# Storing the sample attention's result before w_out and the folded query weights are reloaded

**Profile.** The page is one execution under the profiler, slowest core; times in us unless marked ns, Lnnn a source line. Parts: engine busy times, 40 slices in busy tenths (PEclk is TensorE's granted clock), DMA queues, the critical chain, the costliest instruction groups (busy, mean ns, idle before and its releaser), DMA issues.

```text
span 3155.8 us, 27034 instructions
## 1 busy us (share of the span) xinstructions
PE 2579.4 (82%) x6462; PEld 1122.8 (36%) x6462; DVE 2366.1 (75%) x5111; ACT 1308.1 (41%) x3614; POOL 1221.1 (39%) x1320
## 2 busy tenths in 40 slices
PE   7999845887698778978897879777977798778987
PEld 5444433332243233323342334233423343333321
DVE  3478654597778777877787878887887788787964
ACT  2243312335533454346333643364436443454333
POOL 0113221353336333543354335433453445334542
PEclk9999967999899989998899899999999899989999
DMA  9456679899999999999999999999999999999998
GB/s 364 182 193 237 229 289 366 336 365 414 421 421 413 421 415 421 409 421 410 411 416 421 412 421 414 421 408 421 414 421 414 417 412 418 411 407 420 416 413 371
DMA packets 182220, 1215.20 MB, mean 385 GB/s; under 512 B 19576, under 2 KB 20088, under 8 KB 43688
## 3 DMA queue, kind: packets, MB, share of 16 engines
q0 software_dynamic: 154368, 1124.14, 87.3%
q1 hardware_dynamic: 27696, 89.34, 7.4%
HBM read 1191.68 MB, written 21.91 MB: 385 GB/s over the span
## 4 chain that ended last, share of the span: by engine, by line
PE 39%; DMA 33%; DVE 16%; ACT 5%; issue 4%; POOL 3%; DVEq 0%; SPq 0%; ACTq 0%; POOLq 0%; PEldq 0%
DMA big<-in_wuv,idx 20%; PE Y L1183 18%; DMA slot<-in_wuv,idx 9%; PE S L825 6%; PE S L1111 5%; DVE big L1997 5%; PE S L1087 4%; DVE work L2018 3%; DMA sam<-in_wuv,idx 2%; DVE slot L1997 2%; POOL big L731 1%; DMA sam_dram<-sam 1%; ACT diag L1469 1%; PE S L894 1%; DVE qpw L1808 1%
## 5 line engine op out<-in xcount | busy, mean ns | idle before, releaser
L1183 PE MATMUL Y<-big,diag 128*128 128x512 f32 (+1 forms) x1876 | 968.9, 646 | 238.9 <-ACT diag L1469 229.1
L731 POOL DMA_INDIRECT big<-in_wuv,idx x627 | 608.3, 970 | 1091.8 <-PE Y L1183 488.7
L1997 DVE CUSTOM_DVE_ANT_0 big<-S,big 128x1024 f32<-128x1024 f32 x627 | 766.3, 1224 | 292.9 <-DMA big<-in_wuv,idx 261.7
L1447 ACT ACTIVATE gel<-dots 128x1 f32<-128x1 f32 x1072 | 216.4, 202 | 1532.8 <-DVE dots L1997 1525.0
L1183 PEld LDWEIGHTS Y<-big,diag 128*128 128x128 f32 (+1 forms) x1876 | 349.0, 198 | 767.7 <-issue 754.3
L1183 PE MATMUL Y<-slot,diag 128*128 128x512 f32 (+1 forms) x944 | 480.6, 634 | 139.5 <-ACT diag L1469 135.7
L1997 DVE CUSTOM_DVE_ANT_0 slot<-S,slot 128x1024 f32<-128x1024 f32 x302 | 369.7, 1224 | 159.2 <-DMA slot<-in_wuv,idx 144.8
L731 POOL DMA_INDIRECT slot<-in_wuv,idx x302 | 294.2, 974 | 438.2 <-PE Y L1183 218.8
L1469 ACT ACTIVATE diag<-ident,amp 128x128 f32<-128x128 f32 x770 | 309.1, 401 | 25.2
L1183 PEld LDWEIGHTS Y<-slot,diag 128*128 128x128 f32 (+1 forms) x944 | 172.4, 195 | 399.7 <-issue 394.1
L1111 PE MATMUL S<-big,work 128*128 128x512 f32 x576 | 280.1, 596 | 0.0
(11 more groups left out here) (272 smaller groups left out, 2385.5 us busy)
## 6 DMA issues: line engine op xcount, KB each, us to landing
big<-in_wuv,idx POOLq DMA_INDIRECT x627, 10.1
big<-in_w_in SPq DMA_DIRECT2D x8, 1024.0 KB, 13.1
big<-in_wqT SPq DMA_DIRECT2D x4, 2048.0 KB, 21.5
route_dram<-big SPq DMA_DIRECT2D x4, 2048.0 KB, 11.1
big<-route_dram SPq DMA_DIRECT2D x4, 2048.0 KB, 20.4
slot<-in_wuv,idx POOLq DMA_INDIRECT x302, 10.4
work<-in_x SPq DMA_DIRECT2D x9, 512.0 KB, 7.9
big<-in_xT SPq DMA_DIRECT2D x8, 512.0 KB, 6.6
```

The costliest lines, as they stand in the source:

```text
L731: pool.indirect_dma_start(ring(i), None, wuv, bass.IndirectOffsetOnAxis(ap=idx[t % 2][:, k:k + 1], axis=0)).then_inc(row_landed[s], 16)
L1183: mm = pe.matmul(Y[0:w, m * 512:(m + 1) * 512], diag[:, d * P:d * P + w], v_row(t, k)[:, m * 512:(m + 1) * 512], start=(k == 0), stop=(k = ...
L1447: act.activation(gel[:, s:s + 1], dots[:, s:s + 1], ACT.Gelu).then_inc(act_own, 1)
L1997: dot = dve.tensor_tensor_reduce(out=u_row(t, k), in0=H[:, :], in1=u_row(t, k), scale=1.0, scalar=0.0, op0=ALU.mult, op1=ALU.add, accum_ou ...
```

**Old kernel.**

- median of 3 runs: 3159.26 us (3158.47 to 3159.86)
- the profiled execution's own time: 3157.6 us
- its span in the profile: 3155.8 us
- granted TensorE clock, mean: 0.935
- TensorE busy: 2579.4 us (82%)
- VectorE busy: 2366.1 us (75%)
- ScalarE busy: 1308.1 us (41%)
- GpSimd busy: 1221.1 us (39%)
- DMA, mean over the span: 385 GB/s, 1215.20 MB

**Task.**

```python
def hybrid_layer(x, pos, pool_prev, past_k, past_v, lam, ...):
    h = rmsnorm(x, norm1_g)
    q, k, v, p = jnp.split(h @ w_in, [ATT_WIDTH, 2 * ATT_WIDTH, 3 * ATT_WIDTH], axis=-1)
    ...
    att = attn_blocks(q, k, v, pos, lam)                 # prompt group: 1040 positions
    ...
    att = diff_attn(q, k_all, v_all, pos, ...)           # sample group: 8 sequences x 4 tokens over a paged cache
    att = rmsnorm(att, subln_g) * (1.0 - lam_init)
    pool_y, pool_new = pool_mix(p, pool_prev, pos, w_pool, b_pool, pool_scale)
    x = x + jnp.concatenate([att.reshape(B, T, ATT_WIDTH), pool_y], axis=-1) @ w_out
    x = x + peer(rmsnorm(x, norm2_g), w_query, sub_keys, w_u, w_v)

def blk(xb):                                             # inside peer, for 128 tokens
    q = (xb @ w_query).reshape(PEER_BLOCK, PEER_HEADS, 2, PEER_HALF)
    s = jnp.einsum('thcd,hcnd->thcn', q, sub_keys)
    ...                                                  # top 16 of 16 x 16 pairs of keys, for each of 8 heads
    a = jax.nn.gelu(jnp.einsum('td,thkd->thk', xb, w_u[eidx])) * gate
    return jnp.einsum('thk,thkd->td', a, w_v[eidx])
```

**Change tried.** In `sample_load` on SyncE's queue, the wait for the sample attention's result, the store of the result with the wait for its landing, and the two signals that follow go ahead of the four loads of the folded query weights. The load of w_out comes right behind the signals, and then the four loads with their waits. The transfers, their sizes and their buffers are the same.

```diff
@@ -647,17 +647,17 @@
                 a_load(1)
                 for i in range(KVBUF, 2 * SEQS):
                     kv_load(i)
+                sp.wait_ge(sam_store, n(sam_store))
+                sp.dma_start(sam_dram, sam_o).then_inc(stored, 16)
+                sp.wait_ge(stored, n(stored, 16))
+                sp.sem_inc(sam_over, 1)
+                sp.sem_inc(y_stored, 1)
+                sp.dma_start(w_out_sb, w_out.rearrange("(c p) n -> p c n", p=P)).then_inc(wo_in, 16)
                 sp.wait_ge(samq_used, n(samq_used))
                 for h in range(4):
                     sp.wait_ge(row_free[h], UP_USES[h])
                 for q in range(4):
                     sp.dma_start(big2[:, 4096 * q:4096 * (q + 1)], route_dram[q]).then_inc(route_in, 16)
-                sp.wait_ge(sam_store, n(sam_store))
-                sp.dma_start(w_out_sb, w_out.rearrange("(c p) n -> p c n", p=P)).then_inc(wo_in, 16)
-                sp.dma_start(sam_dram, sam_o).then_inc(stored, 16)
-                sp.wait_ge(stored, n(stored, 16))
-                sp.sem_inc(sam_over, 1)
-                sp.sem_inc(y_stored, 1)
```

**Outcome.** About level: a run takes 0.13% more time than it did.

| | before | after |
|---|---|---|
| median of the timed runs | 3158.66 us | 3161.60 us |
| lowest to highest | 3149.96 to 3163.91 | 3158.89 to 3165.59 |
| profiled execution, its span | 3155.8 us | 3162.4 us |
| ratio after / before | | 1.0013, interval 1.0007 to 1.0019 |

A forecast was written before the change was run, and what follows sets the result against it. The kernel was taken to be held up by the store's transfer waiting behind others. Removing 22 us of wait, less about 8 us of early transfer and some 3 us of new waits, gave 11 us net: 3148 us, range 3139 to 3158.

The forecast's parts named there:

- The wait of 26 us for the store's landing: SyncE's 26.1 us wait before ScalarE's next tile: with the store first, 3 to 6 us, removing some 22 us.
- The query weights lose their head start: From 503 to 524 us, gathers fill only about 12 of 21 us, so about 8 us of transfer become idle time.
- Idle time of 5 us in 550 to 560 us and 5 us in 600 to 620 us: Idle DMA time before the change, 5 us in each of these two stretches, that the backlog of loads can fill.
- New waits for rows and for x: Gathered rows and the tile's x, queued behind the 12 MB of weights, cost some 3 us of new waits.
- 22 less 8 less 3 is 11 us net: Sum: 22 us of wait removed, about 8 us of early transfer lost, some 3 us of new waits; 11 us net.
- From 710 us on the DMA engines are at nine tenths or more in every slice: From about 710 us on the DMA engines are nearly full, so a shift gained before that is kept.
- The strongest way to the other side: Weights take over half the DMA time, gathers starve, x and weights come late: 22 us and 6 more lost, 3165 us.

**Why the prediction was wrong: it added up waits where the DMA engines were the limit.**

The prediction was 3148 us (3139 to 3158), 11 us faster; the kernel became about 4 us slower, 3161.6 us against 3158.7 us.

**The main cause.** Between the sample attention and the next tile's projection the DMA engines are the limit, and the change gives them no less to do. It fills one hole in their work and makes another. Before, 8.39 MB of query weights were issued at 503 us, into a time when the gathers left the engines room; after, they were issued from 529 us, when the engines are full. In 500 to 530 us the engines moved 6.2 MB instead of 11.6 MB (197 GB/s for 20 us and 229 for 10, against 369 and 427): 5.4 MB, or 13 us at the steady 0.416 MB/us, lost. In 550 to 570 us, where the engines had run partly dry because ScalarE waited for the store, they moved 8.5 MB instead of 5.1 MB, and 0.7 MB more in the next 50 us: 10 us regained. The balance by 700 us is 1.45 MB or 3.5 us behind (2 to 5 us, depending on the window counted), and the measured ratio of 1.0013 is 4.1 us. The proof is the undoing of one part. With the query weights issued early again and only the store ahead of w_out, the kernel took 3148.1 us, 0.9968 of the time before (0.9958 to 0.9979), although SyncE waited 14.0 us for its store against 1.7 us in the change. So the store ahead of w_out is worth 10 us, and moving the query weights behind it costs those 10 us and 4 more.

Point by point:

- *The wait of 26 us for the store's landing is a wait behind other transfers, and putting the store first removes about 22 us of it.* Right. SyncE waited 1.7 us for the landing, ScalarE went on at 530.8 us instead of 555.75 us, and the expert steps that had hung on it ran up to 17.4 us earlier.
- *The query weights lose their head start: 8 us of new idle DMA time.* Right by the busy share, too small in bytes. In the stretch that was meant, 503 to 524 us, the share fell from 1.00 to 0.63, 7.8 us of new idle time. But the engines moved only 4.3 MB there instead of 8.5 MB, 10 us at the steady rate, and the hole went on to 530 us: 5.4 MB, 13 us in all.
- *Idle time of 5 us in 550 to 560 us and 5 us in 600 to 620 us takes up the backlog.* Half right. In 550 to 570 us the share rose from 0.51 and 0.88 to 1.01 and 1.02. That gave 3.4 MB, 8 us. In 600 to 620 us the share went only from 0.75 to 0.78.
- *New waits for rows and for x cost about 3 us.* Much too small for the rows. While the query weights loaded, a gather landed every 7.4 us instead of every 2.5 to 3.4 us, and over four steps a lead of 10 us turned into 3 us behind; in all it fell from 17.4 us ahead to 5 us behind, a loss of 22 us. For x the price was nothing: VectorE waited there for TensorE as before (9.3 against 9.7 us).
- *22 less 8 less 3 is 11 us net.* **This is the step that failed.** It subtracted DMA time from an engine's wait, as if the rest of the wait were free time. ScalarE's wait was overlapped: while it lasted, the DMA engines carried weights and gathers at 415 to 427 GB/s, work that had to be done in any case. What the wait was worth is the DMA time left idle during and after it: with the store alone moved to ScalarE's own queue, ScalarE's wait fell by 17 us (26.4 to 9.3 us) at no cost in head start, and the kernel gained 7.6 us, near the 8 us of bytes filled into 550 to 570 us. The prediction held both numbers of the right sum, 10 us of idle time to be filled and 8 us of new idle time, and that is 2 us, no change. Measured in bytes they were 10 and 13 us.
- *From 710 us on the DMA engines are at nine tenths or more in every slice, so a shift gained before is kept to the end.* Right but for the last slice, which reads eight tenths. In five kernels (the change, the weights in smaller rows, the weights first, the store on its own queue, and the change without the 8.39 MB of query weights) the megabytes moved between 500 and 700 us give the final time within 1.5 us, and within 2 us when the window is widened to 0 or to 750 us.
- *The strongest way to the other side: the weights take more than half of the DMA time, the gathers starve, and x and the weights come late.* The first half is what happened, with a share of 66.9% for the weights against 34.0% for the gathers. It gave back the whole lead, but x and the weights still came in time. The 4 us by which the kernel fell behind come from the lost head start, not from x.

**The rival that the share is the cause found no support.** With the same order and rows of 4 KB instead of 16 KB in the query weights, the shares turned round (66.8% for the gathers), gathers landed 3.8 us apart, and the projection began 17 us earlier, at 570.9 us. The kernel took 3165.2 us all the same, by the ratios 2 us more than the change, with intervals that overlap. x, in the same queue behind the weights, came late, and VectorE waited 20.3 us for it. Until 600 us, before that wait, the kernel had moved 35.4 MB from 500 us on against the change's 35.7: a turned share brought no bytes forward, it chose who pays. Whether it would pay with x in time is not shown.

**The rival that the store's path matters more than the loads' order fell.** With the loads in the old order and the store alone on ScalarE's queue the kernel took 3150.2 us (ratio 0.9976, 0.9967 to 0.9985): no better than the 3148.1 us with the store behind the query weights on SyncE's queue, though ScalarE was released 1.4 us earlier, and far from the 3141 us that the 17 us of wait removed would make.

TensorE's clock does not explain the outcome: the mean granted clock of the two profiled executions was 0.935 before and 0.936 after.

Still open: why the new hole cost more in bytes (13 us) than in busy share (0.32 of 20 us and 0.33 of 10 us, 9.7 us); and why the kernel with the query weights first gained 1.3 us more than its bytes account for, where its interval (6.6 to 13.3 us) holds both.

**What to carry to other kernels.**

Where the DMA engines are the limit of the stretches that follow, price a reordering in idle DMA time: add up what it fills and what it opens, and leave the length of the engines' waits out of the sum. Move only the small transfer that others wait for, ahead of those transfers that are not yet issued when it becomes ready; a large load that is already free to go should keep its early place in an underused stretch. After a reordering compare the megabytes moved up to the same time: the difference divided by the steady rate is the gain or the loss at the end, here to some 2 or 3 us.

**What the runs showed of the hardware.**

- In the two stretches read here, in which both queues had work throughout, they shared the DMA engines by the count of packets, not of bytes: 464 against 465 packets in 24 us with rows of 16 KB and 8 KB (66.9% and 34.0% of the time), 838 against 841 in 22 us with rows of 4 KB and 8 KB (34.6% and 66.8%). The longer row had the larger share.
- A queue of its own doesn't bring a small store through at once: for 256 KB in rows of 2 KB the issuing engine waited 9.3 us on ScalarE's queue beside the weights and the gathers, 14.0 us on SyncE's queue behind what was left of the query weights, and 1.7 us where no weights were in flight.
- Issuing can be slow as well: SyncE issued the four loads of 2 MB of the query weights in 4.21 us, but took 51.57 us for the same bytes in sixteen loads of 512 KB, and x, issued at 534.8 us in the one kernel, was issued only at 581.2 us in the other.
